# cmp_w1 chunks dealt among the column blocks of the input projection

## What was changed

The 64 chunks of branch A's stage get one order, `A_ORDER`. Blocks with index 0 and 1 come as before. The blocks with index 2 and 3 are dealt with 7 chunks of cmp_w1 each, one after each chunk but the last; index 4 (268 columns) with the last two; index 5 follows undivided. The first compression product accumulates in banks 4 and 5 instead of 2 and 3. Its gelu, the transposes and the second product are moved from the first block of branch B into block index 5. The splits of the 268-column chunks work on 536 instead of 1024 columns. On VectorE `bias_rows` stands behind the split of chunk 51 instead of 45; the window preparation, the softplus and the gate's product move with the new order.

```diff
--- before.py
+++ after.py
@@ -261,19 +261,31 @@
                 src = rows[:, bass.ds(col, width)]
                 load_chunk(sp, q, k0 + c, src.rearrange("(k p) n -> p k n", p=P))
 
-        def split_hi(act, q, ks):
+        def split_hi(act, q, ks, n=CHUNK):
 
             for k in ks:
                 wait(act, raw_in[k % RING], 16 * (q + k // RING + 1))
                 wait(act, chunk_used, 8 * q + k - SPLIT + 1)
-                nc.scalar.activation(w_hi[:, k % SPLIT, :], raw[:, k % RING, :], ACT.Copy).then_inc(hi_done, 1)
-
-        def split_lo(dve, q, ks):
+                nc.scalar.activation(w_hi[:, k % SPLIT, 0:n], raw[:, k % RING, 0:n], ACT.Copy).then_inc(hi_done, 1)
+
+        def split_lo(dve, q, ks, n=CHUNK):
 
             for k in ks:
                 dve.wait_ge(hi_done, 8 * q + k + 1)
-                nc.vector.tensor_tensor(w_lo[:, k % SPLIT, :], raw[:, k % RING, :], w_hi[:, k % SPLIT, :].bitcast(F32),
+                nc.vector.tensor_tensor(w_lo[:, k % SPLIT, 0:n], raw[:, k % RING, 0:n], w_hi[:, k % SPLIT, 0:n].bitcast(F32),
                                         ALU.subtract).then_inc(lo_done, 1)
+
+        def a_width(k):
+            b, c = A_ORDER[k] if k < len(A_ORDER) else (0, 0)
+            return CHUNK if b is None else 2 * A_BLOCKS[b][1]
+
+        def split_hi_a(act, k0, k1):
+            for k in range(k0, k1):
+                split_hi(act, 0, (k,), a_width(k))
+
+        def split_lo_a(dve, k0, k1):
+            for k in range(k0, k1):
+                split_lo(dve, 0, (k,), a_width(k))
 
         def mm_chunk(pe, q, k, lhs, kts, out, first, last, w=BW):
 
@@ -646,6 +658,18 @@
 
 
 
+        BOTH, LAST = "ASASASASASASASA", "AAASAAASAA"
+        A_ORDER = [(b, c) for b in (0, 1) for c in range(NCH)]
+        for b, plan in ((2, BOTH), (3, BOTH), (4, LAST)):
+            s0 = sum(n is None for n, _ in A_ORDER)
+            A_ORDER += [(b, plan[:i].count("A")) if kind == "A" else (None, s0 + plan[:i].count("S")) for i, kind in enumerate(plan)]
+        A_ORDER += [(5, c) for c in range(NCH)]
+        A_END = [A_ORDER.index((b, NCH - 1)) + 1 for b in range(6)]
+        CMP_END = A_ORDER.index((None, 15)) + 1
+        assert len(A_ORDER) == 8 * Q_B
+
+
+
 
         AMID_A, AMID_B, AMID_C = (4, 1, 32), (36, 1, 48), (4, 2, 24)
 
@@ -680,12 +704,14 @@
                 load_block(sp, 0, wi, 2 * P * k, c, width=w, nch=1, k0=k)
                 if k < 3:
                     load_x(k + 1)
-            for b, (c, w) in enumerate(A_BLOCKS[1:]):
-                load_block(sp, b + 1, wi, 0, c, width=w)
-            for s in range(2):
-                w1 = d["cmp_w1"][s]
-                for c in range(NCH):
-                    load_chunk(sp, 6 + s, c, w1[4 * P * c:4 * P * (c + 1), :].rearrange("(k p) n -> p k n", p=P))
+            for k in range(NCH, len(A_ORDER)):
+                b, c = A_ORDER[k]
+                if b is None:
+                    rows = d["cmp_w1"][c // NCH][4 * P * (c % NCH):4 * P * (c % NCH + 1), :]
+                    load_chunk(sp, 0, k, rows.rearrange("(k p) n -> p k n", p=P))
+                else:
+                    col, w = A_BLOCKS[b]
+                    load_block(sp, 0, wi, 2 * P * c, col, width=w, nch=1, k0=k)
             for b in range(6):
                 load_block(sp, Q_B + b, wi, 0, A_COLS + GATE_COLS + BW * b)
             for m in range(3):
@@ -863,60 +889,76 @@
                 turn(pe, j, xres[:, :, BW * j:BW * (j + 1)], (x_in[j], 16))
 
             mm_block(pe, 0, 0, 0, lh, need=(lhs_ready, 0), turns=turn_x, turn_at=0)
-            for b in range(1, 6):
-                def hook():
-                    turn(pe, T_CMP, zA[:, :, 1024:1536], (acc_free, 1))
-                mm_block(pe, b, b, b % 2, lh, w=A_BLOCKS[b][1], hook=hook if b == 1 else None)
-                if b == 3:
+            def turn_cmp():
+                turn(pe, T_CMP, zA[:, :, 1024:1536], (acc_free, 1))
+
+            mm_block(pe, 1, 1, 1, lh, hook=turn_cmp)
+
+            def cmp_chunk(n, k):
+
+                s, c = n // NCH, n % NCH
+                if n == 0:
+                    pe.wait_ge(lhs_ready, T_CMP + 1)
+                pe.wait_ge(lo_done, k + 1)
+                whi = w_hi[:, k % SPLIT, :].rearrange("p (a b) -> p a b", a=4)
+                wlo = w_lo[:, k % SPLIT, :].rearrange("p (a b) -> p a b", a=4)
+                o = ps[0:30, 4 + s, 0:256]
+                for j in range(4):
+                    l = 4 * c + j
+                    nc.tensor.matmul(o, ch[0][:, s, l, :], whi[:, j, :], start=l == 0, stop=False)
+                    nc.tensor.matmul(o, ch[0][:, s, l, :], wlo[:, j, :], start=False, stop=False)
+                    m = nc.tensor.matmul(o, ch[1][:, s, l, :], whi[:, j, :], start=False, stop=l == CMP_LEN - 1)
+                m.then_inc(chunk_used, 1)
+
+            for k in range(2 * NCH, A_END[4]):
+                b, c = A_ORDER[k]
+                if b is None:
+                    cmp_chunk(c, k)
+                else:
+                    if c == 0:
+                        pe.wait_ge(acc_free, b - 1)
+                    w = A_BLOCKS[b][1]
+                    mm_chunk(pe, 0, k, lh, (2 * c, 2 * c + 1), acc(b % 2, w), c == 0, c == NCH - 1, w)
+                if (b, c) == (3, NCH - 1):
 
                     pe.wait_ge(small_in, 16 * N_SMALL)
                     pe.wait_ge(squares_done, 8)
                     nc.tensor.matmul(ps[0:24, 6, 0:384], rel_sb, oh_rev, start=True, stop=True)
                     for s in range(2):
-                        for c in range(4):
-                            a = 255 + P * (1 - s) - 4 * CMP_STRIDE * c - (CMP_LEN - 1)
-                            m = nc.tensor.matmul(ps[:, 7, P * s + 32 * c:P * s + 32 * (c + 1)], oh_cmp[:, a:a + P], rel4,
+                        for x in range(4):
+                            a = 255 + P * (1 - s) - 4 * CMP_STRIDE * x - (CMP_LEN - 1)
+                            m = nc.tensor.matmul(ps[:, 7, P * s + 32 * x:P * s + 32 * (x + 1)], oh_cmp[:, a:a + P], rel4,
                                                  start=True, stop=True)
                     m.then_inc(setup_pe, 1)
 
-            pe.wait_ge(lhs_ready, T_CMP + 1)
-            pe.wait_ge(acc_free, 6)
...
+            def cmp_end(c):
+
+                if c == 2:
+                    pe.wait_ge(cmp_gelu, 1)
+                    for x in range(4):
+                        m = nc.tensor.transpose(ps[:, 4, 30 * x:30 * (x + 1)], hgr[:, P * x:P * (x + 1)], ident[0:30, 0:30])
+                    m.then_inc(cmp_pe, 1)
+                if c == 5:
+                    pe.wait_ge(cmp_gelu, 2)
+                    for h in range(2):
+                        nc.tensor.matmul(ps[:, 5, 0:30], w2[:, 0, h, :], hg[:, 0, h, :], start=h == 0, stop=h == 1)
+                    for kv in range(KV):
+                        for h in range(2):
+                            m = nc.tensor.matmul(ps[0:N_CMP, 6 + kv, 0:P], hg[:, 1, h, N_CMP * kv:N_CMP * (kv + 1)], w2[:, 1, h, :],
+                                                 start=h == 0, stop=h == 1)
+                    m.then_inc(cmp_pe, 1)
+
+            mm_block(pe, 7, 5, 1, lh, w=A_BLOCKS[5][1], each=cmp_end)
 
             def bc_chunks(c0, c1):
 
                 for c in range(c0, c1):
                     if c % 8 == 0:
-                        pe.wait_ge(acc_free, U_B + c // 8)
+                        pe.wait_ge(acc_free, U_B + c // 8 if c else U_B - 1)
                     mm_chunk(pe, Q_B, c, lh, (2 * (c % 8), 2 * (c % 8) + 1), acc(0), c % 8 == 0, c % 8 == 7)
 
-            bc_chunks(0, 2)
-            pe.wait_ge(cmp_gelu, 1)
...
-            bc_chunks(3, AMID_A[0])
+            bc_chunks(0, AMID_A[0])
+            pe.wait_ge(acc_free, U_B)
             pe.wait_ge(cmp_done, 1)
             pe_attend(pe, ua, 0, 0, 0, TA, lambda i: bc_chunks(amid(AMID_A, i - 1), amid(AMID_A, i)))
             bc_chunks(AMID_A[2], AMID_B[0])
@@ -1191,34 +1233,43 @@
                     squares(xres[:, :, BW * j:BW * (j + 1)], j, ssp)
             root(0, ST["root"], ST["mean"])
             act.wait_ge(stat_v, 2)
-            for b, (c, w) in enumerate(A_BLOCKS):
-                split_hi(act, b, range(8 if b == 0 else 6, 12))
-                if b < 5:
-                    scaled(b, b, 8 * b + 8, lambda tt, c=c, w=w: zA[:, tt, c:c + w], ST["rstd"], b % 2, w=w)
-                    split_hi(act, b, (12, 13))
-                    if b == 1:
-
-                        act.wait_ge(cw_ready, 1)
-                        for x in range(4):
-                            i = nc.scalar.activation(ch[0][:, x // 2, :, N_CMP * (x % 2):N_CMP * (x % 2 + 1)],
-                                                     cwin[x].rearrange("p (l c) -> p l c", l=CMP_LEN), ACT.Copy)
-                        i.then_inc(thi_done, 1)
-                else:
-                    act.wait_ge(sp_v, 1)
-                    nc.scalar.activation(sp_e, sp_t, ACT.Exp).then_inc(sp_a, 1)
-                    act.wait_ge(chunk_used, 48)
```

(74 more changed lines are left out.)

## The computation

```python
h = rms_norm(x, norm_mix[layer])
(a_q, a_kc, a_vc, a_ks, a_vs, a_kw, a_vw, a_gate,
 b_q, b_k, b_v, c_q, c_k, c_v, merge_gate) = jnp.split(h @ w_in[layer], SPLIT_POINTS, axis=-1)
...
def nsa_compress(kv, pos_emb, w1, w2):       # once for keys, once for values; w1 is 4096 x 256
    idx = jnp.arange(n_cmp)[:, None] * CMP_STRIDE + jnp.arange(CMP_LEN)[None, :]
    blocks = kv[:, idx] + pos_emb[None, None, :, None, :]
    blocks = jnp.moveaxis(blocks, 3, 2).reshape(b, n_cmp, n_kv, CMP_LEN * d)
    return jax.nn.gelu(blocks @ w1) @ w2
...
logits = logits + bias_tbl[t5_bucket(dist)]  # the attention of all branches adds a bias by distance
```

## Baseline

| | before |
|---|---|
| median of 3 runs | 3432.85 us (3432.84 to 3436.27) |
| span of the profiled execution | 3435.4 us (the runs of this kernel are the three above) |
| TensorE busy | 3298.2 us, 96% |
| weight loads of TensorE busy | 2742.8 us, 80% |
| VectorE busy | 1957.1 us, 57% |
| ScalarE busy | 1671.2 us, 49% |
| GpSimd busy | 176.8 us, 5% |
| HBM read, written | 603.22 MB, 6.82 MB |

### One profiled run, no edit

How to read it: one execution, slowest core, us unless ns; L and a number is a source line. 1 busy time by engine, 2 the same in 40 slices (tenths; PEclk the granted TensorE clock), 3 DMA queues, 4 the chain that set the end, 5 groups by cost and what they waited for, 6 DMA issues and landing times.

```text
span 3435.4 us, 41395 instructions
## 1 busy us (share of the span) xinstructions
PE 3298.2 (96%) x15346; PEld 2742.8 (80%) x15346; DVE 1957.1 (57%) x2331; ACT 1671.2 (49%) x2256; POOL 176.8 (5%) x181
## 2 busy tenths in 40 slices
PE   8799999999999999999989989999989798999998
PEld 7678878878888888888877878888878677888886
DVE  5466655555555555556556666556655656664665
ACT  5454544444444434445545455445554745554553
POOL 0022100000000000001000100000010011000001
PEclk9899999999999999999999999999999899999999
DMA  7765556656666566664656556666545534656653
GB/s 240 193 198 149 155 169 192 194 178 197 188 187 193 186 187 186 195 184 152 181 167 178 167 161 182 195 191 184 188 148 143 172 125 159 190 184 195 184 180 132
DMA packets 325173, 612.36 MB, mean 178 GB/s; under 512 B 19436, under 2 KB 46392, under 8 KB 324368
## 3 DMA queue, kind: packets, MB, share of 16 engines
q1 hardware_dynamic: 320768, 594.05, 56.8%
q0 software_dynamic: 4240, 16.06, 1.6%
HBM read 603.22 MB, written 6.82 MB: 178 GB/s over the span
## 4 chain that ended last, share of the span: by engine, by line
PE 93%; DVE 3%; DMA 2%; ACT 1%; issue 1%; POOL 0%; SPq 0%; DVEq 0%; ACTq 0%
PE ps L288 29%; PE ps L290 29%; PE ps L289 29%; PE ps L327 2%; DMA raw<-cmp_w 1%; PE ps L430 1%; PE ps L454 1%; ACT w_hi L269 1%; DVE w_lo L275 1%; PE ps L419 0%; POOL main L804 0%; PE ps L456 0%; DVE xres L1797 0%; DVE stats L1511 0%; PE ps L432 0%
## 5 line engine op out<-in xcount | busy, mean ns | idle before, releaser
L275 DVE TENSOR_TENSOR w_lo<-raw,w_hi 128x1024 fp32r<-128x1024 f32 x1142 | 1429.4, 1259 | 1259.6 <-ACT w_hi L269 1256.5
L269 ACT ACTIVATE w_hi<-raw 128x1024 fp32r<-128x1024 f32 x1142 | 1203.5, 1059 | 1527.5 <-PE ps L290 1471.1
L288 PE MATMUL ps<-w_hi,l_hi 128*128 128x512 f32 (+2 forms) x2848 | 1113.7, 391 | 13.8 <-issue 6.3
L289 PE MATMUL ps<-w_lo,l_hi 128*128 128x512 f32 (+2 forms) x2848 | 1099.2, 386 | 1.3 <-issue 1.3
L290 PE MATMUL ps<-w_hi,l_lo 128*128 128x512 f32 (+2 forms) x2848 | 1100.1, 386 | 0.0
L288 PEld LDWEIGHTS ps<-w_hi,l_hi 128*128 128x128 f32 x2848 | 539.0, 189 | 121.5 <-issue 10.7
L288 PE MATMUL ps<-w_hi,m_hi 128*128 128x512 f32 (+1 forms) x1600 | 623.4, 390 | 10.4 <-DVE main L1821 5.5
L290 PEld LDWEIGHTS ps<-w_hi,l_lo 128*128 128x128 f32 x2848 | 538.0, 189 | 108.4 <-issue 1.5
L289 PEld LDWEIGHTS ps<-w_lo,l_hi 128*128 128x128 f32 x2848 | 539.0, 189 | 100.8
L290 PE MATMUL ps<-w_hi,m_lo 128*128 128x512 f32 (+1 forms) x1600 | 619.4, 387 | 0.0
L289 PE MATMUL ps<-w_lo,m_hi 128*128 128x512 f32 (+1 forms) x1600 | 619.1, 387 | 0.0
(11 more groups left out here) (293 smaller groups left out, 1548.3 us busy)
## 6 DMA issues: line engine op xcount, KB each, us to landing
raw<-ffn_up SPq DMA_DIRECT2D x256, 512.0 KB, 4.0
raw<-w_in SPq DMA_DIRECT2D x176, 512.0 KB, 3.7
raw<-w_mlp_in SPq DMA_DIRECT2D x128, 512.0 KB, 3.8
raw<-w_mlp_out SPq DMA_DIRECT2D x128, 512.0 KB, 3.9
raw<-ffn_down SPq DMA_DIRECT2D x128, 512.0 KB, 4.6
raw<-ab_w_in SPq DMA_DIRECT2D x64, 512.0 KB, 3.8
raw<-w_branch SPq DMA_DIRECT2D x48, 512.0 KB, 4.5
raw<-cd_w_in SPq DMA_DIRECT2D x40, 512.0 KB, 4.2
```

Source lines behind the costliest of these rows:

```text
L269: nc.scalar.activation(w_hi[:, k % SPLIT, :], raw[:, k % RING, :], ACT.Copy).then_inc(hi_done, 1)
L275: nc.vector.tensor_tensor(w_lo[:, k % SPLIT, :], raw[:, k % RING, :], w_hi[:, k % SPLIT, :].bitcast(F32), ALU.subtract).then_inc(lo_done, 1)
L288: nc.tensor.matmul(o, xh, hi[:, j, :], start=first and j == 0, stop=False)
L289: nc.tensor.matmul(o, xh, lo[:, j, :], start=False, stop=False)
```

## Expected

TensorE, busy for 96% of the span, was taken as the bound, so only idle or slow stretches could be won. Attention starting 11 us earlier, less about 1 us for the clock, gave 3423 us against 3434 before, range 3414 to 3430.

## Measured

Run time stayed within half a per cent, down by 0.32%.

| | before | after |
|---|---|---|
| median of 6 runs | 3434.38 us (3432.84 to 3436.27) | 3424.56 us (3422.24 to 3426.39) |
| ratio, 95% interval | | 0.9968 [0.9957, 0.998] |
| span of the profiled execution | 3435.4 us | 3420.5 us |
| first transposes of the attention | 197.45 us | 187.08 us |

What follows compares the result with a forecast made beforehand.

Steps and rivals of the forecast that it cites:

- the stretch that is lost, and to what: TensorE from bias rows to attention: 72.8 us for about 44 us of work, 29 us lost waiting for cmp_w1 during the write.
- the place of the write: VectorE forms the bias rows at 133.4 us, behind 14 more cmp chunks and 8 fewer narrow ones; the write then takes about 40 us.
- the start of the attention and the sum: VectorE may start attention only at about 186 us instead of 197.45, 11 us earlier; the kernel takes 3423 us.
- the change would fail only if writing and reading back took over 60 us: Wider transfers of block 6 slow the table's write and read-back; attention starts at about 197 us again, the kernel takes 3434 us.
- what holds the attention until then: Before the attention, TensorE is through at about 169 us; a wait of some 15 us for the bias follows.
- a few us of transfer wait: All the transfer waiting expected in TensorE's work behind the bias rows, until about 169 us.
- The 1 us for the slow clock: About 1 us of the 11 us gain goes to the clock falling in the new wait for the bias.
- the narrow splits: Shortening the narrow chunks' splits saves nothing, since ScalarE already waits 0.39 us for TensorE before each.

## Afterwards

### Why the prediction was right

- **Right: the stretch that is lost, and to what.** It was said that from VectorE's bias rows (124.67 us) to the attention (197.45 us) some 29 us are lost, because the chunks of cmp_w1 wait while the 4.6 MB table of biases is written. With the table written once instead of 128 times the old order took 3410.0 instead of 3434.8 us, 25 us less, and no split waited for cmp_w1 any more.
- **Right: the place of the write.** The bias rows were to be formed at 133.4 us; the write was issued at 133.53 us and took 37.8 us, until 171.6 us.
- **Right: the start of the attention and the sum.** Forecast were 186 us and 3423 us; measured were 187.08 us and 3424.56 us. The forecast's own terms (133.4 us, 40 us for the write, 11 us to read it back) add up to 184.4 us and not to 186, and the biases were there at 184.64 us.
- **Right: the change would fail only if writing and reading back took over 60 us.** They took 51.1 us, from 133.53 to 184.64 us. By the forecast's own start of 133.4 us, 60 us would have led to 193.4 us and not to the 197 us that it names.
- **Wrong: what holds the attention until then.** The prediction had TensorE done with its chunks at about 169 us, after "a few us of transfer wait", and then idle for some 15 us until VectorE has its biases. The trace shows the reverse. The waits after (120 to 200 us; us, times, longest):

```profile
ACT w_hi L269 <- DMA raw<-w_in: 26.8, 8, 6.0
...
PE ps L300 <- DVE w_lo L275: 13.6, 4, 4.7
...
DVE w_lo L275 <- DMA main<-bias_rows: 5.7, 1, 5.7
```

  ScalarE waited 26.8 us for w_in. VectorE waited 5.7 us for the biases, until 184.64 us, and TensorE worked through that on four wide chunks and came to the transposes at 187.08 us without a gap. The term that was mis-sized is the price of a narrow chunk beside the write: taken as a few us for all, it measured 6.6 us for each chunk against 1.45 us of products. The forecast of the start held by luck. It is the later end of two chains: the biases, forecast for 186 us, came at 184.64 us, and the chain of transfers and products, forecast for about 169 us, ended at 187.08 us, just behind them. Nothing in the prediction says that it would not end later. The 1 us for the slow clock was placed in the wait for the biases. In fact the granted clock was low in the transfer waits, 0.56 of full speed between 160 and 170 us, and the first wide chunk still ran with 0.43 us from product to product instead of 0.23.
- **Right: the narrow splits.** Alone they measured 3433.27 us beside 3434.78 us, a ratio of 0.9995 [0.9985, 1.0005].
- **Not seen: a wait for banks.** Of the 29 us said to be lost to transfers, 5.2 us were something else: before, TensorE also stood still until ScalarE had emptied block 5's banks (the part of the accumulator memory into which the first compression product goes too), with two table loads of 1.28 us in between. With this wait alone taken away the kernel took 3433.83 us beside 3434.75 us: while the table is written, the wait hides behind the missing chunks.

**The main cause.** While the table is written, the weight stream moves on by packets, not by bytes: 512 packets took 12.7 us, 256 packets 6.6 us (268 KB) and 6.7 us (512 KB), and 512 KB in 128 packets 3.6 us, that is 25 to 28 ns a packet each time. The last price comes from an experiment: with cmp_w1 read in rows of 4 KB, and nothing else changed, the old order took 3424.7 us beside 3434.8 us. Between 150 and 160 us before, the engines moved 311 packets of the weight queue and 312 of the write. The Trainium skill, DMA: Bandwidth & Descriptors, section "Queues, rings and completion order", says that each DMA engine takes the queues that have work in turn, a packet at a time. The trace agrees with that by these equal counts.

The change takes the costliest chunks (512 packets for 1.4 us of products) out of the write's time and puts narrow ones (256 packets for 1.45 us) there. In numbers of the traces: the write ends 8.2 us later (171.57 instead of 163.38 us), but from its end to the attention it is 15.5 us instead of 34.1, as no chunk of cmp_w1 is left by then; 18.6 - 8.2 = 10.4 us.

The dealing is not needed for it: with the 16 chunks undivided, but ahead of the write, the kernel took 3424.21 us, and the attention started within 0.3 us of the changed kernel. The narrow splits and the other banks, each put alone into the kernel before, measured no gain (ratios 0.9995 and 0.9999). The moved gelu and second product were not measured alone; before, they stand between 187 and 195 us, where TensorE is busy all the time, so they left no idle time there to be won.

**What comes on top without the write.** With the table written once instead of 128 times, the new order is still faster, 3402.5 beside 3410.0 us, and its attention starts 6.7 us earlier. By the traces that is the wait for block 5's banks: 5.2 us of idle time and a granted clock of 0.83 around it in the old order, no idle time and full clock in the new one. With the banks alone changed, 1.9 us of the idle time were left, as the splits of cmp_w1 stood behind ScalarE's copies of block 5. The times could not confirm the part of the banks (3409.4 beside 3410.0 us, each with an interval of some 6 us either way).

### What to carry to other kernels

When a weight stream starves, look first at what else the DMA engines carry at that moment, and count the packets of both. Under such a transfer place the chunks with the most compute per packet, and read what can be read in long rows in long rows. An idle stretch that lies ahead of a starved one can be worth nothing while the starved one is there: removing 5.2 us of it gave 0.9 us here, within the noise. So find the wait that ends last before removing the one that is easiest to see. And where a forecast is the later of two chains, work out the price of each: one of them can be far off without showing in the time.

### What the runs showed of the hardware

- Beside the write of 4.6 MB from 24 partitions to DRAM, the DMA engines moved 174 GB/s at 0.76 of their time (150 to 160 us before), with one packet of 1 KB for each write packet of about 4.6 KB; with the table read back instead, 346 GB/s (170 to 180 us). The write took 37.4 to 37.9 us beside weights in rows of 1 KB or of 1,072 bytes, and 38.6 us beside rows of 4 KB: the larger packets of the other queue hardly slowed it.
- A full stream of cmp_w1 in rows of 1 KB, without the big write, kept up with TensorE: in the old order with the table written once, ScalarE split 512 KB about every 1.4 us and never waited for a transfer. Between 144 and 150 us the engines moved 324 GB/s there, nearly all of it in packets under 2 KB.
